# Neighbourhood attention: values and sums in 32-column tiles, a unit's division done in pieces

### What is the reference?

```python
s_win = jnp.einsum('brqhd,brkwhd->bhrqkw', qg, kb).astype(jnp.float32) * scale \
    + bias.astype(jnp.float32)[None]
s_win = jnp.where(col_ok[:, None, :], s_win, NEG_INF).reshape(Bq, H, rows, GRID_W, kr * GRID_W)
s_ctx = jnp.einsum('brqhd,bchd->bhrqc', qg, kc).astype(jnp.float32) * scale
p = jax.nn.softmax(jnp.concatenate([s_win, s_ctx], axis=-1), axis=-1).astype(v.dtype)
...
o = jnp.einsum('bhrqkw,brkwhd->brqhd', p_win, vb) + jnp.einsum('bhrqc,bchd->brqhd', p_ctx, vc)
...
y = jnp.concatenate([y_c, y_d], axis=-1) * jax.nn.silu(z)
x = x + gate * (y @ w_out)
```

### Which lines change?

Values: each head's 64 columns are computed as two matmuls of 32 columns. Sums: the weights are 32 columns of 2.0 instead of 64, and the queries 0 to 255 and 256 to 511 go to different partitions, so that bank 5 holds 256 columns. All sums of a step come behind all its values. VectorE copies and inverts 256 columns instead of 512 and spreads the result back to 512 columns over 64 partitions by eight copies of 32 partitions, into an unused part of another buffer. The division is laid between the steps: half of the spreading after the bias product of p = 2, half after p = 3, the gate's product after p = 4, the output's after p = 5; in the last three units all of it comes after p = 2.

```diff
--- before.py
+++ after.py
@@ -1392,6 +1392,7 @@
     nf_pe, nk_a, nq_d, nt_a, nz_d = (sem("na_projected"), sem("na_k_copied"), sem("na_q_copied"), sem("na_gate_tanh"),
                                      sem("na_gate_ready"))
     nb_ex, ns_pe, ne_a, ne_m, np_pe = sem("na_bias_exp"), sem("na_scores"), sem("na_exp"), sem("na_biased"), sem("na_pv")
+    no_b = sem("na_recips_spread")
     no_a, no_d, no_r, no_g, no_n = sem("na_o_by_act"), sem("na_o_by_dve"), sem("na_recip"), sem("na_gate_divided"), sem("na_y")
     AR.reset()
     VA = AR.alloc([NT, 4, 192], BF16)
@@ -1402,7 +1403,8 @@
     NSZ = [AR.alloc([512], F32), AR.alloc([512], F32)]
     NTH = AR.alloc([512], F32)
     NO = AR.alloc([512], F32)
-    ND = AR.alloc([512], F32)
+    ND = AR.alloc([256], F32)
+    NDB = GATE[:, 1, 0:512]
 
     STEPS = []
     for hg in range(4):
@@ -1634,11 +1636,20 @@
                 q0 = (i0 - 4 * G) * 128
                 last = p == LASTP and c == len(pack) - 1
                 for h in range(2):
-                    pe.matmul(bank(4)[64 * h:64 * (h + 1), q0:q0 + ni * 128], VA[:, j, hg, 128 * h:128 * h + 64],
-                              PT[n % 3][:, h, o * 128:(o + ni) * 128], start=(p == 0), stop=last, skip_group_check=True)
+                    for d in range(2):
+                        r = 64 * h + 32 * d
+                        pe.matmul(bank(4)[r:r + 32, q0:q0 + ni * 128], VA[:, j, hg, 128 * h + 32 * d:128 * h + 32 * (d + 1)],
+                                  PT[n % 3][:, h, o * 128:(o + ni) * 128], start=(p == 0), stop=last, skip_group_check=True)
+            for c, (j, i0, ni, s0, o) in enumerate(pack):
+                q0 = (i0 - 4 * G) * 128
+                last = p == LASTP and c == len(pack) - 1
                 for h in range(2):
-                    m = pe.matmul(bank(5)[64 * h:64 * (h + 1), q0:q0 + ni * 128], VA[:, j, hg, 64:128],
-                                  PT[n % 3][:, h, o * 128:(o + ni) * 128], start=(p == 0), stop=last, skip_group_check=True)
+                    for half in range(2):
+                        lo, hi = max(q0, 256 * half), min(q0 + ni * 128, 256 * (half + 1))
+                        if lo < hi:
+                            r = 64 * h + 32 * half
+                            m = pe.matmul(bank(5)[r:r + 32, lo - 256 * half:hi - 256 * half], VA[:, j, hg, 64:96],
+                                          PT[n % 3][:, h, o * 128 + lo - q0:o * 128 + hi - q0], start=(p == 0), stop=last, skip_group_check=True)
             m.then_inc(np_pe, 1)
 
         for f in range(9):
@@ -1735,17 +1746,30 @@
         def divide(u):
             dve.wait_ge(np_pe, (LASTP + 1) * (u + 1))
             if u > 0:
-                dve.wait_ge(no_n, u)
-            dve.tensor_copy(ND, bank(5)).then_inc(no_d, 1)
+                dve.wait_ge(no_b, 2 * u)
+            dve.tensor_copy(ND, bank(5)[:, 0:256]).then_inc(no_d, 1)
             dve.wait_ge(no_d, u + 1)
             dve.reciprocal(ND, ND).then_inc(no_r, 1)
 
+        def spread(u, h):
+            if h == 0:
+                dve.wait_ge(no_r, u + 1)
+                if u > 0:
+                    dve.wait_ge(no_g, u)
+            for half in range(2):
+                r = 64 * h + 32 * half
+                for to in range(2):
+                    k = dve.tensor_copy(NDB[64 * h + 32 * to:64 * h + 32 * (to + 1), half * 256:(half + 1) * 256], ND[r:r + 32, :])
+            k.then_inc(no_b, 1)
+
+        def gate(u):
+            dve.wait_ge(nz_d, u + 1)
+            dve.wait_ge(no_b, 2 * (u + 1))
+            dve.tensor_tensor(NSZ[u % 2], NSZ[u % 2], NDB, op=ALU.mult).then_inc(no_g, 1)
+
         def finish(u):
             hg, G = u // 4, u % 4
-            dve.wait_ge(no_r, u + 1)
             dve.wait_ge(no_a, u + 1)
-            dve.wait_ge(nz_d, u + 1)
-            dve.tensor_tensor(NSZ[u % 2], NSZ[u % 2], ND, op=ALU.mult).then_inc(no_g, 1)
             dve.wait_ge(no_g, u + 1)
             dve.tensor_tensor(YT[:, 4 + hg, G * 512:(G + 1) * 512], NO, NSZ[u % 2], op=ALU.mult).then_inc(no_n, 1)
 
@@ -1765,13 +1789,29 @@
                 from_fill(fill_at[n - 1])
             if n >= 2 and STEPS[n - 2][2] == LASTP:
                 divide(4 * STEPS[n - 2][0] + STEPS[n - 2][1])
-            if n >= 3 and STEPS[n - 3][2] == LASTP:
-                finish(4 * STEPS[n - 3][0] + STEPS[n - 3][1])
+            u = n // (LASTP + 1) - 1
+            if hg == 3 and G > 0 and p == 2:
+                spread(u, 0)
+                spread(u, 1)
+                gate(u)
+                finish(u)
+            elif u >= 0 and p >= 2 and (hg < 3 or G == 0):
+                if p == 2:
+                    spread(u, 0)
+                elif p == 3:
+                    spread(u, 1)
+                elif p == 4:
+                    gate(u)
+                elif p == 5:
+                    finish(u)
             if out_tile(n) is not None:
                 dve_out1(dve, out_tile(n))
                 if out_tile(n) >= 4:
                     dve_scale1(dve, out_tile(n) - 4)
         divide(15)
+        spread(15, 0)
+        spread(15, 1)
+        gate(15)
         finish(15)
         for t in range(TAIL, NTL):
             dve_out1(dve, t)
```

### What did one profiled run look like?

How to read it: one execution, slowest core, us unless ns; L and a number is a source line. 1 busy time by engine, 2 the same in 40 slices (tenths; PEclk the granted TensorE clock), 3 DMA queues, 4 the chain that set the end, 5 groups by cost and what they waited for, 6 DMA issues and landing times.

```text
span 1152.5 us, 20280 instructions; the slowest of 8 cores (1141.9 to 1152.5 us)
## 1 busy us (share of the span) xinstructions
PE 972.9 (84%) x6782; PEld 398.8 (35%) x6852; DVE 647.9 (56%) x997; ACT 691.9 (60%) x909; POOL 105.4 (9%) x167
## 2 busy tenths in 40 slices
PE   4668988868998989988898885899899898988874
PEld 1224444522332323322344442343343333323321
DVE  1438886744233433333578985662413868775767
ACT  2238764688998998988756552412135767764522
POOL 4121110000000000000011112100100000001212
PEclk9879999988999999989899997999899999999987
DMA  9993652580121211414113338220520223043646
GB/s 177 171 247 67 130 93 42 85 168 14 39 49 39 48 39 38 85 36 113 37 72 131 110 110 191 101 29 1 82 27 2 24 33 65 1 92 56 154 99 240
DMA packets 58337, 96.20 MB, mean 83 GB/s; under 512 B 17399, under 2 KB 39383, under 8 KB 57853
## 3 DMA queue, kind: packets, MB, share of 16 engines
q0 software_dynamic: 39376, 38.47, 23.2%
q1 hardware_dynamic: 18862, 56.43, 15.6%
HBM read 100.53 MB, written 16.81 MB: 102 GB/s over the span
## 4 chain that ended last, share of the span: by engine, by line
PE 51%; DVE 16%; issue 11%; DMA 10%; ACT 10%; another core or an unknown queue 1%; DVEq 1%; POOL 0%; ACTq 0%; SPq 0%; POOLq 0%
PE PS L769 6%; PE PS L1605 6%; ACT ARENA L836 5%; PE PS L780 5%; DMA YT<-w_ada 4%; PE PS L791 3%; PE PS L976 3%; PE PS L1582 3%; PE PS L1505 3%; PE PS L1266 2%; PE PS L807 2%; PE PS L1617 2%; PE PS L1637 2%; PE PS L607 2%; DMA ARENA<-x 2%
## 5 line engine op out<-in xcount | busy, mean ns | idle before, releaser
L836 ACT ACTIVATE ARENA<-PS 128x1024 bf16<-128x1024 f32 (+1 forms) x296 | 275.6, 1031 | 28.0 <-PE PS L769 26.4
L1699 ACT ACTIVATE ARENA<-PS 128x1024 bf16<-128x1024 f32 (+1 forms) x112 | 108.2, 993 | 66.6 <-PE PS L1617 66.5
L769 PE MATMUL PS<-ARENA 64*128 64x512 bf16 (+1 forms) x592 | 118.2, 392 | 17.7 <-ACT ARENA L836 7.5
L780 PE MATMUL PS<-ARENA 128*64 128x512 bf16 (+1 forms) x592 | 95.3, 402 | 14.3 <-DVE YT L860 14.1
L1605 PE MATMUL PS<-HT,W 128*128 128x512 bf16 (+1 forms) x395 | 91.6, 374 | 3.0 <-issue 2.6
L976 PE MATMUL PS<-HT,W 128*128 128x512 bf16 (+1 forms) x318 | 71.2, 378 | 10.6 <-ACT ARENA L1089 6.0
L993 PE MATMUL PS<-ARENA,YT 128*128 128x512 bf16 x278 | 69.3, 401 | 11.1 <-DVE ARENA L1166 9.6
L866 DVE TENSOR_SCALAR YT<-PS,VT 128x512 bf16<-128x512 f32 (+1 forms) x20 | 14.0, 698 | 114.6 <-PE PS L807 114.6
L769 PEld LDWEIGHTS PS<-ARENA 64*128 64x128 bf16 x592 | 32.8, 93 | 130.9 <-issue 130.8
L1505 PE MATMUL PS<-W,YT 128*128 128x512 bf16 x249 | 59.0, 393 | 8.7 <-DVE YT L1750 4.8
L1637 PE MATMUL PS<-ARENA 128*64 128x512 bf16 (+3 forms) x288 | 50.2, 349 | 15.8 <-DVE ARENA L1761 15.8
(11 more groups left out here) (219 smaller groups left out, 1596.4 us busy)
## 6 DMA issues: line engine op xcount, KB each, us to landing
YT<-w_ada POOLq DMA_DIRECT2D x12, 1024.0 KB, 12.3
XTB<-x SPq DMA_DIRECT2D x16, 512.0 KB, 5.9
xs<-ARENA SPq DMA_DIRECT2D x16, 512.0 KB, 2.9
W<-w_in POOLq DMA_DIRECT2D x6, 1024.0 KB, 30.3
out<-ARENA SPq DMA_DIRECT2D x12, 512.0 KB, 5.0
ARENA<-ARENA SPq DMA_DIRECT2D x64, 82.7 KB, 2.1
ARENA<-x SPq DMA_DIRECT2D x10, 512.0 KB, 4.5
ARENA<-ARENA SPq DMA_DIRECT2D x64, 65.8 KB, 2.0
```

What stands on the lines that cost most here:

```text
L769: m = pe.matmul(PSt[n % 2][:, h * 512:h * 512 + qn], KT[64 * h:64 * (h + 1), kt * 128:(kt + 1) * 128], QT[64 * h:64 * (h + 1), p, q0:q0 + ...
L780: pe.matmul(bank(4 + u % 2)[64 * h:64 * (h + 1), 0:qn], VA0[:, kt, 128 * h:128 * h + 64], PTs[n % NPT][:, h, 0:qn], start=first, stop=last)
L836: act.activation(PTs[n % NPT][:, :, 0:qn], PSt[n % 2][:, :].rearrange("p (a n) -> p a n", a=2)[:, :, 0:qn], AF.Exp, scale=0.125).then_inc( ...
L1699: act.activation(PT[n % 3][:, :, 0:used], PSt[n % 2][:, :].rearrange("p (h q) -> p h q", h=2)[:, :, 0:used], AF.Exp).then_inc(ne_a, 1)
```

### How fast was the old version?

| what | value |
|---|---|
| time, median of 3 runs | 1158.21 us |
| time of the profiled execution | 1154.37 us |
| span of the profiled execution, slowest core | 1152.5 us |
| TensorE matmul busy (PE) | 972.9 us, 84% |
| VectorE busy (DVE) | 647.9 us, 56% |
| ScalarE busy (ACT) | 691.9 us, 60% |
| 920 to 960 us: PE, DVE, ACT busy of 40 us | 36.63, 30.03, 29.17 us |
| 920 to 960 us: granted TensorE clock | 1.00 |

### What was expected?

TensorE was taken to set the neighbourhood stage's pace at full clock. Shorter sums 10 us plus regained waits 5 us, less about 3 us of new waits, made 12 us faster: 1146 us, range 1138 to 1155 us.

### Did it help?

New time over old: 1.0065, so slower.

The kernel after takes 1163.8 us (median of 12 runs, beside 1156.55 us for the kernel before, also 12): a ratio of 1.0065, with a 95% interval of 1.005 to 1.008. It is slower, by about 7.5 us. Runs in which the cores of one die ran at a lower clock than the others are left out of every ratio, while the times in us are medians of all runs of a kernel. The profiled execution took 1162.29 us, with a span of 1160.4 us on its slowest core, against 1154.37 and 1152.5 us before.

What follows compares the result with a forecast made beforehand.

Steps and rivals of the forecast that it cites:

- A step of TensorE gets 0.11 us shorter: Neighbourhood stage: sums in four side-by-side 32-column tiles were to take about 0.11 us less in a full 512-query step.
- The 108 full steps therefore give 10 us: Columns of 108 full steps at 0.11 us each: 12 us, less perhaps 2 us for more instructions in split pieces.
- VectorE's busy time is nearly unchanged, so only the pieces' place counts: Division on VectorE: reciprocal from 3.35 to about 1.7 us, eight spreading copies add 2.2 us; busy time only cut into pieces.
- the 5 us of waits that I counted as regained: TensorE's waits for VectorE's first bias product, about 14 us over 16 units: 5 us of them were to be regained.
- The last three units keep their copies together, and the end changes by some 0.2 us: Last three units: copies stay in one piece, and the end of the last unit was to move by some 0.2 us.
- No cost from the clock: Neighbourhood stage: TensorE was taken to work at full granted clock; the sum held no clock term.
- The other side: small copies make later bias products late, 24 us lost, 1172 us: Rival: VectorE's small copies delay later bias products 1.5 us per unit, 24 us lost against 10 gained; no separate chance given.

### Why was the prediction wrong?

I forecast 12 us faster; the kernel is 7.5 us slower. The main cause is the eight spreading copies of a unit on VectorE, which lie on the path that TensorE waits for. With these copies left out from the last four units alone the changed kernel took 1145.88 us, 0.991 of the kernel before, and with them left out in all units but the first 1136.07 us, 0.980 of it. The copies thus cost about 28 us (1163.8 less 1136.07; the two kernels ran on different chips, and the ratios to the kernel before, 1.0065 and 0.980, make it 30 us), and without them the change would have been worth some 20 us.

- *A step of TensorE gets 0.11 us shorter.* Right: from 0.88 to 0.76 us from the values of one step to those of the next. Four 32-column tiles run side by side, and half as many columns stream for the sums.
- *The 108 full steps therefore give 10 us.* Wrong as a gain in time. In the first twelve units the time fell from 151.7 to 150.6 us only, while without copies it fell to 137.7 us. There TensorE's busy time fell by 10.0 us, close to the 9.7 us that the 81 full steps of these units should give at 0.12 us each, so the saving is real. With the copies it fell by 5.3 us, at a granted clock of 0.968 instead of 1.000, and the idle time rose from 13.8 to 18.0 us: TensorE arrived sooner and waited for VectorE instead.
- *VectorE's busy time is nearly unchanged, so only the pieces' place counts.* The first half is right: a unit saves 1.60 us in the reciprocal and 0.27 us in the copy out of PSUM, and pays 8 x 0.289 = 2.3 us, so VectorE's total rose by 7.0 us. The second half let me treat that time as if it lay aside. The time that was saved stood in front of the bias product of p = 2, the time that was added stands in front of later bias products, of the queries' copy and of the output's product. TensorE's wait for the queries' copy at the three changes of heads rose from 1.6 to 6.6 us. Of the 5 us of waits that I counted as regained, nothing is left: in the first twelve units, on the slowest core of each kernel, the waits for VectorE and ScalarE went from 12.9 to 16.7 us (10.3 + 1.6 + 1.0 before; 7.7 + 6.6 + 2.4 after).
- *The last three units keep their copies together, and the end changes by some 0.2 us.* This is the step that failed most. I compared the length of VectorE's chain and left out who arrives when. At the second of the three places where the final output projection is woven in, the output's product released TensorE 6.5 us after the reciprocal's start before the change (1065.22 to 1071.68) and 7.5 us after it now (1066.05 to 1073.51). TensorE was ready 4.7 us after that start before and is ready 3.6 us after it now, since its steps are shorter and it no longer waits for the first bias product. The wait rose from 1.8 to 3.9 us, and over the three projections from 4.8 to 11.6 us. Half of the rise is VectorE's product coming later, half is TensorE coming sooner by just the 1.1 us that it had waited for the bias product; that wait had only moved. The end changed by 1.9 us and not by 0.2: from the last reciprocal on it took 41.4 us instead of 39.5, and 38.5 without the copies.
- *No cost from the clock.* I took TensorE to work at full granted clock and had no term for it. That was not so even before: in the three units from the 13th reciprocal on the clock was 0.945 on the mean of the cores, and 13 of the 24 sets of matmuls behind the woven output projections' waits of 1.5 to 2.0 us were slow (over 4.8 us instead of 3.6). After the change, behind waits of 3.2 to 4.1 us, all 24 were slow and the clock was 0.881. With the copies of the last four units left out, behind waits of 0.9 to 1.6 us, one was slow, and the clock was 0.979. On the slowest cores the 16 matmuls behind the first wait took 6.53 us after 3.79 us of waiting, and 3.61 us after 1.30. So the copies lengthened these three units twice: by 7.9 us of idle time and by 6.9 us of busy time with the same matmuls. The length of the wait alone does not settle it, as sets behind 1.58 us took 3.61 us on one core and 6.43 us on another of the same execution of the kernel before. The Trainium skill says in "TensorE: Matmul & The Clock Gate", Part 1, that the clock is gated by how busy TensorE has been of late; the trace agrees in its direction, with more slow sets where TensorE had been idle for longer.
- *The other side: small copies make later bias products late, 24 us lost, 1172 us.* The place was off, the size wasn't. The bias products' own waits fell; what the copies made late was the output's product and the queries' copy. The 28 us that the copies cost come close to the 24 us that I gave this rival, while the change without them gained 20 us and not 10. As the waits were other ones, and the clock was in neither sum, that closeness is luck.

Laying the division between the steps did help where it was done: with all of it in one piece after the bias product of p = 2 in every unit, the kernel took 1178.67 us, a ratio of 1.0176 to the kernel before instead of 1.0065, 13 to 15 us more. In the last three units the woven projection needs the output's product at p = 3, and there the pieces stayed together.

Not settled: with tiles and division of the last four units as they were before the change, and only the sums of a step still behind all its values, the last three units took 75.4 us instead of 73.3, at a clock of 0.923 instead of 0.945. Most of the 2 us is busy time (63.9 us instead of 62.3, idle time 11.5 instead of 11.0), with 22 slow sets of matmuls instead of 13 behind waits as short as before. Whether the order of the sums does it or something in the changed units ahead, no run here shows.

### What carries over to other kernels?

Replacing one long instruction by a shorter one and several small ones is priced by what each of them stands in front of, not by the engine's total: here 1.9 us saved in a unit and 2.3 us added came to a loss, as the added ones stood before what TensorE waits for next. When one engine is made quicker, work out anew when it arrives at each wait; a wait that vanishes early returns at the next one. And a wait on TensorE can count twice, once as idle time and once in slower matmuls behind it: here 6.9 of the 14.8 us that the copies cost in the last three units were of the second kind.

### What did the hardware show that was not expected?

- Going from one tile shape to another costs TensorE about 0.1 us: 0.33 us from four 512-column matmuls in 128x32 tiles to sums in 128x64 tiles, 0.23 us where the sums are in 128x32 tiles as well, and 0.24 us where both are in 128x64. The kernel with only its values in 32-column tiles has 84 such changes more in twelve units; TensorE was busy there for 8.7 us more and the units took 5 us more.
- A copy of 256 fp32 columns over 32 partitions takes 289 ns of VectorE; eight in a row took 2.38 us. The whole reciprocal of 128x256 takes 1753 ns.
- Half-clock matmuls follow short waits too, and not on every core: behind waits of 1.5 to 2.0 us 13 of 24 sets of 16 matmuls took over 4.8 us instead of 3.6 before the change.
- The granted clock can differ between cores with the same work: from the 4th reciprocal to the 5th the changed kernel took 12.7 to 12.8 us at a clock of 1.00 on three cores, and 14.3 to 14.4 us at 0.88 to 0.90 on the other five; before the change it was 13.3 us on all.
